# Expert gate and up products of a mixture-of-experts block: units of two k chunks by half a weight row over three PSUM banks, in place of four k chunks by a quarter row over two

**Trace summary.** The page is one execution under the profiler, slowest core; times in us unless marked ns, Lnnn a source line. Parts: engine busy times, 40 slices in busy tenths (PEclk is TensorE's granted clock), DMA queues, the critical chain, the costliest instruction groups (busy, mean ns, idle before and its releaser), DMA issues.

```text
span 1274.8 us, 19171 instructions
## 1 busy us (share of the span) xinstructions
PE 1247.1 (98%) x8001; PEld 1191.4 (93%) x8001; DVE 920.7 (72%) x614; ACT 793.0 (62%) x650; POOL 0.2 (0%) x4
## 2 busy tenths in 40 slices
PE   8999999999999999999999999999999999999995
PEld 7999999999999999899999989989989989989994
DVE  5556545445465578888878878879878888887885
ACT  5574444334565467777677767767767767766773
POOL 0000000000000000000000000000000000000000
PEclk9999999999998999999999999999999999999998
DMA  9644565553443659989999999999999999999991
GB/s 313 196 145 153 194 207 172 185 191 120 155 160 113 227 178 365 355 307 368 349 323 338 361 329 332 362 339 328 354 352 314 366 344 319 363 340 314 362 361 51
DMA packets 141649, 350.62 MB, mean 275 GB/s; under 512 B 6304, under 2 KB 66080, under 8 KB 133408
## 3 DMA queue, kind: packets, MB, share of 16 engines
q1 hardware_dynamic: 141600, 349.92, 77.4%
HBM read 348.85 MB, written 1.05 MB: 274 GB/s over the span
## 4 chain that ended last, share of the span: by engine, by line
PE 94%; DVE 2%; ACT 1%; SPq 1%; DMA 1%; issue 1%; DVEq 0%; ACTq 0%
PE ps L925 91%; PE ps L1248 2%; DMA raw<-in_w_in_dram 1%; PE ps L1012 1%; DVE wlo L577 0%; PE ps L1164 0%; ACT whi L324 0%; SPq L241 0%; PE ps L1041 0%; SPq L258 0%; ACT yb L351 0%; ACT pT L406 0%; PE ps L1073 0%; ACT z L387 0%; DVE xs L826 0%
## 5 line engine op out<-in xcount | busy, mean ns | idle before, releaser
L577 DVE TENSOR_TENSOR wlo<-raw,whi 128x2816 fp32r<-128x2816 f32 (+1 forms) x246 | 734.6, 2986 | 292.8 <-ACT whi L331 149.5
L324 ACT ACTIVATE whi<-raw 128x2816 fp32r<-128x2816 f32 x195 | 497.9, 2553 | 247.5 <-PE ps L925 247.5
L925 PE MATMUL ps<-whi,hThi 128*128 128x352 f32 (+1 forms) x1760 | 472.4, 316 | 1.1 <-ACT hThi L483 0.7
L925 PE MATMUL ps<-whi,hTlo 128*128 128x352 f32 (+1 forms) x1760 | 467.2, 313 | 0.0
L925 PE MATMUL ps<-wlo,hThi 128*128 128x352 f32 (+1 forms) x1760 | 466.6, 313 | 0.0
L925 PEld LDWEIGHTS ps<-whi,hThi 128*128 128x128 f32 x1760 | 318.9, 190 | 4.0 <-issue 1.7
L925 PEld LDWEIGHTS ps<-wlo,hThi 128*128 128x128 f32 x1760 | 319.9, 190 | 0.1
L925 PEld LDWEIGHTS ps<-whi,hTlo 128*128 128x128 f32 x1760 | 319.6, 190 | 0.0
L331 ACT ACTIVATE whi<-raw 128x2048 fp32r<-128x2048 f32 (+1 forms) x51 | 111.2, 2181 | 147.7 <-PE ps L925 140.6
L925 PE MATMUL ps<-whi,aThi 128*128 128x512 f32 (+1 forms) x560 | 171.1, 352 | 1.5 <-DVE aTlo L728 1.5
L925 PE MATMUL ps<-whi,aTlo 128*128 128x512 f32 (+1 forms) x560 | 168.4, 347 | 0.0
(11 more groups left out here) (143 smaller groups left out, 542.0 us busy)
## 6 DMA issues: line engine op xcount, KB each, us to landing
raw<-in_moe_w_gate_dram SPq DMA_DIRECT2D x64, 1408.0 KB, 8.2
raw<-in_moe_w_up_dram SPq DMA_DIRECT2D x64, 1408.0 KB, 8.3
raw<-in_moe_w_down_dram SPq DMA_DIRECT2D x64, 1408.0 KB, 8.1
raw<-in_w_in_dram SPq DMA_DIRECT2D x22, 1024.0 KB, 5.5
raw<-in_dense_w_gate_dram SPq DMA_DIRECT2D x8, 1408.0 KB, 6.0
raw<-in_dense_w_up_dram SPq DMA_DIRECT2D x8, 1408.0 KB, 6.0
raw<-in_dense_w_down_dram SPq DMA_DIRECT2D x8, 1408.0 KB, 6.3
raw<-in_w_out_dram SPq DMA_DIRECT2D x8, 1024.0 KB, 5.3
```

What stands on the lines that cost most here:

```text
L324: nc.scalar.activation(whi[:, s, first_part:], slot[:, first_part:], ACT.Copy).then_inc(hi_ready, 1)
L577: nc.vector.tensor_tensor(wlo[:, s, start:width], slot[:, start:width], whi[:, s, start:width].bitcast(f32), ALU.subtract).then_inc(lo_rea ...
L925: return nc.tensor.matmul(out_ap, lhsT, rhs, start=start, stop=stop)
```

**Starting point.**

| | before |
|---|---|
| median of the measured executions | 1271.07 us (1270.93 to 1278.26) |
| span of the profiled execution | 1274.8 us |
| PE busy | 1247.1 us (98%) |
| PEld busy | 1191.4 us (93%) |
| DVE busy | 920.7 us (72%) |
| ACT busy | 793.0 us (62%) |
| mean granted TensorE clock | 0.991 |
| moved by DMA | 350.62 MB, mean 275 GB/s |

**Task.**

```python
def moe_swiglu(h, w_router, w_gate, w_up, w_down):      # h [1, 256, 1024]
    ...                                                  # top 2 of 8 experts, softmax of their logits
    def expert_block(args):
        xb, e = args
        return (jax.nn.silu(xb @ w_gate[e]) * (xb @ w_up[e])) @ w_down[e]   # 1024 -> 2816 -> 1024
    ...                                                  # scatter back, weighted by the gates
```

**Change tried.** A gate or up unit becomes 2 k chunks of half the row (1408 columns each), cut in three PSUM banks of 470, 470 and 468 columns: 2 x 3 passes x 3 banks = 18 matmuls where there were 4 x 3 x 2 = 24, and as many columns. Gate of half a row uses banks 0 to 2, up banks 3 to 5. A half now takes four gate units and four up units. Silu and the multiplication with the up product are done per half of the row, each in two instructions (2 x 470 columns, 468 columns). Their places in the order move, and so do those of the activation transposes (six groups, one after each of units 8, 9, 10, 16, 17, 18; before, five groups after units 9, 10, 11, 16, 17). The rotating use of banks 6 and 7 gives way to fixed banks for the gather, the transposes and the combine, with their own semaphores. The four combine sums go to four banks, and TensorE waits for their additions after unit 27. The loads of gate and up weights read 2 runs of 1408 elements per partition where they read 4 of 704.

```diff
+FHALF = F // 2
+BANK_COLS = ((0, 470), (470, 470), (940, 468))
+A_BANK = (6, 7, 6, 0, 1, 2)
+G_BANK = (3, 4, 5, 3)
+C_BANK = ((4, 5), (3, 6))
+FIRST_PARTS = (0, 2, 1, 3)
...
+        def gate_psum(b, banks):
+            return ps[:, b:b + 2, 0:470] if banks == 2 else ps[:, b, 0:BANK_COLS[b][1]]
+
+        def up_psum(b, banks):
+            return ps[:, 3 + b:5 + b, 0:470] if banks == 2 else ps[:, 3 + b, 0:BANK_COLS[b][1]]
...
             def moe_loads(base, off, e):
                 for i in range(16):
-                    w = (moe_w_gate, moe_w_up)[(i % 4) // 2][0]
+                    w = (moe_w_gate, moe_w_up)[(i % 8) // 4][0]
                     src = w.rearrange("e (k p) n -> p e k n", p=P)[
-                        :, one(e), 4 * (i % 2):4 * (i % 2) + 4, (i // 4) * GC:(i // 4 + 1) * GC]
+                        :, one(e), 2 * (i % 4):2 * (i % 4) + 2, (i // 8) * FHALF:(i // 8 + 1) * FHALF]
...
 # ScalarE, one expert
-                    if i % 4 == 1 and i < 20:
-                        g = (i - 5) // 4
-                        act.wait_ge(unit_used, off + (base + 4 * g + 2))
-                        nc.scalar.activation(
-                            act_b[:, g * GC:(g + 1) * GC].rearrange("p (h n) -> p h n", h=2),
-                            ps[:, 0:2, 0:HC], ACT.Silu).then_inc(m_silu, 1)
                     if not (last and i >= U_EXPERT):
                         split(base + i, off, rounds, LAST_PART if last and i == U_EXPERT - 1 else 0)
...
+                    if i in (6, 14):
+                        act.wait_ge(unit_used, off + (base + i - 2))
+                        silu((i - 6) // 8, 0, 2)
+                    if i in (7, 15):
+                        silu((i - 7) // 8, 2, 1)
...
+                    if i in (11, 12, 13, 19, 20, 21):
+                        j = i - 11 if i < 19 else i - 16
+                        act.wait_ge(a_filled, k * 6 + (6 * k0 + j + 1))
+                        a_hi_part(j)
 # VectorE, one expert
+            def products(half, b, banks):
+                a = piece(act_h[half], b, banks)
+                nc.vector.tensor_tensor(a, up_psum(b, banks), a, ALU.mult).then_inc(m_mul, 1)
...
-                    if i in (6, 10, 14, 18):
-                        g = (i - 6) // 4
-                        dve.wait_ge(m_silu, k * 4 + (4 * k0 + g + 1))
-                        dve.wait_ge(unit_used, off + (base + 4 * g + 4))
-                        a = act_b[:, g * GC:(g + 1) * GC].rearrange("p (h n) -> p h n", h=2)
-                        nc.vector.tensor_tensor(a, ps[:, 2:4, 0:HC], a, ALU.mult).then_inc(m_mul, 1)
+                    if i in (10, 18):
+                        h = (i - 10) // 8
+                        dve.wait_ge(m_silu, k * 4 + (4 * k0 + 2 * h + 2))
+                        dve.wait_ge(unit_used, off + (base + i - 2))
+                        products(h, 0, 2)
+                        products(h, 2, 1)
 # TensorE, one unit
-            def block_unit(n, kh, bank, off=0):
+            def half_rows_unit(n, kk, bank, off=0):
 
                 s = n % RING
 
                 pe.wait_ge(lo_ready, off + (n + 1))
-                for k in range(4):
-                    kk = 4 * kh + k
-                    xh, xl = (h[:, kk, 0:P] for h in (hThi, hTlo))
-                    for lhsT, w, st, en in ((xh, whi, kk == 0, False), (xh, wlo, False, False), (xl, whi, False, kk == KD - 1)):
-                        for h in range(2):
-                            c0 = k * GC + h * HC
-                            ins = mm(ps[:, bank + h, 0:HC], lhsT, w[:, s, c0:c0 + HC], st, en)
+                for k in range(2):
+                    xh, xl = (h[:, 2 * kk + k, 0:P] for h in (hThi, hTlo))
+                    first, last = kk == 0 and k == 0, kk == 3 and k == 1
+                    for lhsT, w, st, en in ((xh, whi, first, False), (xh, wlo, False, False), (xl, whi, False, last)):
+                        for b, (c0, wd) in enumerate(BANK_COLS):
+                            ins = mm(ps[:, bank + b, 0:wd], lhsT, w[:, s, k * FHALF + c0:k * FHALF + c0 + wd], st, en)
                 ins.then_inc(unit_used, 1)
 # TensorE, one expert
-            def expert(base, off, uses, use_off, k, k0, last):
+            def expert(base, off, k, k0, last):
+                for i in range(4, 24 if last else 28):
+                    if i == 8:
+                        pe.wait_ge(m_silu, k * 4 + (4 * k0 + 2))
+                    if i == 12:
+                        pe.wait_ge(m_mul, k * 4 + (4 * k0 + 2))
                     if i == 16:
-
-                        for j in range(3):
-                            read(uses + 2 + j, use_off)
+                        pe.wait_ge(a_lo_done, k * 6 + (6 * k0 + 3))
+                    if i in (20, 21, 22):
+                        pe.wait_ge(a_lo_done, k * 6 + (6 * k0 + i - 16))
...
                     moe_unit(i, base, off, k0 // NE + 1 if last and i == U_EXPERT - 1 else None)
...
+                    if i == 8:
+                        pe.wait_ge(m_mul, k * 4 + (4 * k0 + 2))
+                        pe.wait_ge(selT_ready, k + (k0 + 1))
+                        a_columns(0)
                     if i == 9:
-                        pe.wait_ge(m_mul, k * 4 + (4 * k0 + 2))
+                        a_columns(1)
+                    if i == 10:
+                        pe.wait_ge(a_lo_done, k * 6 + (6 * k0 + 1))
+                        a_columns(2)
                     if i == 16:
                         pe.wait_ge(m_mul, k * 4 + (4 * k0 + 4))
...
+                    if i in (16, 17, 18):
+                        a_columns(i - 13)
...
+                    if i == 27:
+                        pe.wait_ge(c_added, k * 4 + (4 * k0 + 4))
```

More of the change, by code:

```diff
@@ L112, in build @@
         act_b = sb("act_b", [P, F])
+        act_h = [act_b[:, h * FHALF:(h + 1) * FHALF] for h in range(2)]
         dense_stack = ExitStack()
@@ L197, in build, with piece @@
         out_t = out[0].rearrange("(t p) d -> p t d", p=P)
-        def block_src(w, kh, g):
-            return w.rearrange("(k p) n -> p k n", p=P)[:, 4 * kh:4 * kh + 4, g * GC:(g + 1) * GC]
         def blk(slot_ap):
-            return slot_ap.rearrange("p (k n) -> p k n", k=4)
+            return slot_ap.rearrange("p (k n) -> p k n", k=2)
+        def piece(half_ap, b, banks=1):
+            c0, wd = BANK_COLS[b]
+            part = half_ap[:, c0:c0 + banks * wd]
+            return part.rearrange("p (j n) -> p j n", j=2) if banks == 2 else part
         @block.sync
@@ L481, in gather_copy, with silu @@
                 act.wait_ge(g_filled, count)
-                dst = (hThi, hTlo)[part // 2][:, 4 * (part % 2):4 * (part % 2) + 4, 0:P]
-                nc.scalar.activation(dst, ps[:, part, :].rearrange("p (k n) -> p k n", k=4),
+                dst = (hThi, hTlo)[part % 2][:, 4 * (part // 2):4 * (part // 2) + 4, 0:P]
+                nc.scalar.activation(dst, ps[:, G_BANK[part], :].rearrange("p (k n) -> p k n", k=4),
                                      ACT.Copy).then_inc(g_freed, 1)
-            def expert(base, off, rounds, uses, use_off, k, k0, last):
-                use = uses
-                for i in range(5, 29):
-                    if i % 4 == 1 and i < 20:
-                        g = (i - 5) // 4
-                        act.wait_ge(unit_used, off + (base + 4 * g + 2))
-                        nc.scalar.activation(
-                            act_b[:, g * GC:(g + 1) * GC].rearrange("p (h n) -> p h n", h=2),
-                            ps[:, 0:2, 0:HC], ACT.Silu).then_inc(m_silu, 1)
+            def silu(half, b, banks):
+                nc.scalar.activation(piece(act_h[half], b, banks), gate_psum(b, banks), ACT.Silu).then_inc(m_silu, 1)
@@ L495, in expert, with a_hi_part @@
+            def a_hi_part(j):
+                half, jj = divmod(j, 3)
+                m = min(4, FH - 4 * jj)
+                c0 = (half * FH + 4 * jj) * P
+                nc.scalar.activation(aThi[:, c0:c0 + m * P], ps[:, A_BANK[j], 0:m * P], ACT.Copy).then_inc(a_hi, 1)
+            def expert(base, off, rounds, k, k0, last):
+                for i in range(5, 29):
                     if not (last and i >= U_EXPERT):
                         split(base + i, off, rounds, LAST_PART if last and i == U_EXPERT - 1 else 0)
[L497 to L514, removed]
+                    if i in (6, 14):
+                        act.wait_ge(unit_used, off + (base + i - 2))
+                        silu((i - 6) // 8, 0, 2)
@@ L528, in experts @@
                         split(base + i)
-                for k in range(4):
-                    gather_copy(4 * NE * p + k + 1, k)
+                for k, part in enumerate(FIRST_PARTS):
+                    gather_copy(4 * NE * p + k + 1, part)
                 for i in range(3, 5):
@@ L535, in experts @@
                     nc.scalar.activation(small[:, 31:32], small[:, 30:31], ACT.Silu).then_inc(act_step, 1)
[L536 removed]
```

(119 more changed lines are left out.)

76 lines of the change are left out of this document (24 added, 52 removed).

**Effect.** About level: a run takes 0.41% less time than it did.

| | before | after |
|---|---|---|
| median (8 runs of each on the same chips) | 1272.53 us (1270.87 to 1278.26) | 1268.04 us (1265.2 to 1272.07) |
| ratio after to before, 95% interval | | 0.9959 [0.9942, 0.9975] |
| span of the profiled execution | 1274.8 us | 1266.1 us |
| PE busy, instructions | 1247.1 us, 8001 | 1239.3 us, 7233 |
| PEld busy | 1191.4 us | 1123.6 us |

The change makes the kernel 0.4% faster: about 5 us by the ratio, 4.5 us by the medians.

A forecast was written before the change was run, and what follows sets the result against it. TensorE was taken to bound the expert stage, so time changes only if it issues less or begins to wait. 1271.1 - 2.7 (units) + 0.4 (given back) gave about 1268.8 us, range 1263 to 1277 us.

The forecast's parts named there:

- a matmul has hardly a price of its own: Expert stage on TensorE: matmuls of 352 and of 512 columns both cost about 0.46 ns a column.
- its own line through the two lengths: Gate and up units: 0.215 us for 470 columns, so 3.86 us a unit against 3.88 us, 2.7 us in all.
- the sixth group of transposes: Activation transposes on TensorE: one group more gives back some tenths of a us in total, 0.4 in the sum.
- The close wait: Transposes behind unit 8: VectorE's half-row product takes about 1.7 us and ends about 0.3 us before unit 8 ends.
- the slower side: Late VectorE product holds TensorE 0.9 us at 16 places, or 470-column pieces stream slower: near 1285 us; over 1% slower: 0.09.

**Why the prediction was right, with its gain half too small.**

The forecast was 1268.8 us, no change beyond 1%; the changed kernel takes 1268.04 us, 0.9959 [0.9942, 0.9975] of the time before.

**Main cause.** TensorE bounds the expert stage, busy without a gap at a granted clock of 1.00, and it gets through the same columns sooner. 1408 columns in three matmuls of 470, 470 and 468 take 0.640 us in most rows; in four of 352 they took 2 x 0.3233 = 0.647 us. All gate and up matmuls of an expert together take 61.88 us where they took 62.42 us, and a whole expert takes 100.73 us where it took 101.21 us: 0.48 us less, 3.8 us over eight experts.

**That a matmul has hardly a price of its own: right only in part.** The forecast left the price aside in words, but its own line through the two lengths holds one of about 4 ns a matmul, and its whole gain comes from that. Kernels that differ in how 1408 columns are cut show about as much. The times are sums over an expert, from each gate or up matmul's start to the next matmul's start, in the profiled executions:

| columns of the matmuls, in order | matmuls | us |
|---|---|---|
| 352, 352, 352, 352 (the kernel before) | 384 | 62.42 |
| 384, 320, 384, 320 | 384 | 62.19 |
| 256, 256, 512, 384 | 376 | 63.29 |
| 256, 512, 256, 384 | 376 | 62.13 |
| 470, 470, 468 (the changed kernel) | 288 | 61.88 |
| 470, 470, 468, three passes bank by bank | 288 | 61.73 |
| 512, 512, 384 | 288 | 61.77 |

Each sum over 288 matmuls is smaller than each one over more. With the two pieces of 256 columns as one of 512, 88 fewer matmuls save 0.36 us, 4.1 ns each; against 470, 470 and 468 columns it is 2.8 ns each. At these prices the 96 matmuls that an expert has fewer now are 0.26 to 0.39 us of the 0.54 us; it is an estimate, as no run changed the number and left all lengths alone. The rest goes by the cut: 384 and 320 columns in place of 352 and 352 save 0.22 us with the same number of matmuls. Making the operands change at each of the 18 matmuls and not at each third cost nothing (an expert took 100.54 us).

What makes four pieces of 352 columns dear stays open, and it is not the lengths alone. In the changed kernel the 12 passes just ahead of the combine take 0.647 us and the others 0.640 us, with the same three pieces. In the kernel with 256, 512, 256 and 384 columns, too, a pass takes 0.640 us in some rows and 0.647 us in others. A price read from a few passes can be off by 1% for this reason.

In the Trainium skill, page "TensorE: Matmul & The Clock Gate", section "Back-to-back issue gap", the gap of isolated matmuls is the columns at 2.4 GHz plus 2.5 ns. As an estimate by that page it would be 149 ns for 352 columns and 198 ns for 470, where the streams here took 161.7 and 213.3 ns. By its 2.5 ns six matmuls fewer would save 15 ns a unit, where 40 ns was measured in regular rows. For streams the same section has 131 ns at 512 columns; here it was 233 ns, so this trace does not agree with either figure.

**The term that was mis-sized.** The prediction drew a line through 352 columns at 0.162 us and 512 at 0.2335 us and read 0.215 us for 470, so 3.86 us a unit and 2.7 us in all. The gain of a unit is a small difference of two sums of nearly 4 us: unrounded, the line gives 3.0 us in all, and 18 times its rounded 0.215 us would be 3.87 us a unit and give half of that. In regular rows a piece of 470 columns took 0.2133 us and a unit 3.84 us: 5.1 us in all (128 units of 0.040 us). An error of 1 ns in a spacing of 214 ns, taken 18 times, halved the gain. The 512 columns came from the down units; in gate and up passes cut as 512, 512 and 384 columns, 1408 columns took 0.640 us on average, where the line gives 0.643 us. A spacing is best taken from matmuls that stand in the same kind of row.

**What is given back: more than forecast, and for other reasons.** The prediction had 0.4 us for the sixth group of transposes. From 5.1 us down to 3.8 us it is 1.3 us in all, 0.16 us an expert. The sixth group has no part in it. Before, seven transposes in a row took 0.758 us; now four and three take 0.390 and 0.281 us, and the extra interruption makes one more matmul start 0.085 us late, so the sums agree within 0.01 us. Half of the 0.16 us is the 12 passes ahead of the combine, which take 0.647 us in place of 0.640 us. 0.05 us goes to the transposes behind unit 8, told below. Some 0.03 us is lost at the first pass behind each of four interruptions, which takes about 0.09 us more than a regular one, where it took 0.08 us more before.

**The close wait: met as forecast, but not free.** The product of half a row was forecast to take 1.7 us and to end 0.3 us ahead of the transposes. It takes 1.68 us and ends 0.20 us ahead. TensorE's windows show no idle time, so neither this wait nor the pieces at 470 and 940 columns made the slower side come true (the 16 x 0.9 us on top of 1268.8 us would have been 1283 us, where the prediction said near 1285 us). The four transposes behind unit 8 still take 0.445 us. With the pieces of 256, 256, 512 and 384 columns the product ended 0.38 us ahead of them and they took 0.39 us; with 512, 512 and 384 columns it ended 0.17 us ahead and they took 0.46 to 0.47 us in most experts. Behind unit 16, though, it ends 0.21 us ahead and four transposes take 0.40 us, so the time to spare is not all that counts. DMA, with runs twice as long, is busy for 0.92 to 0.94 of two windows of 50 us (0.93 to 0.97 before), and TensorE waits for none of it.

**What the prediction did not have.** Ahead of the last norm VectorE idled for 2.94 us in the kernel before and idles for 0.40 us in the changed one. There it jumps over the branch for large experts. With 32 waits more inside that branch, which is not taken, the changed kernel idled for 2.73 us again, and from the last combine matmul to the end took 12.3 us in place of 10.4 us. The change had made that part of the program another length, and the end takes 10.4 us where it took 12.6 us: 2.2 us of the gain is this. The Trainium skill, page "Runtime: NRT & Kernel Launch", section "Instruction fetch mechanics", says that a taken branch whose target is not in the two pages held must fetch the page first. The trace agrees: only the length of what is jumped over was changed, and a packet of an instruction queue falls into each of the three long idle times (2.6 to 2.9 us) and into none of the five short ones (0.4 us). The medians do not show it, 1267.65 us with the 32 waits and 1268.04 us without them; the lowest times do, at 1267.14 and 1265.20 us.

Together, 3.8 us and 2.2 us are 6.0 us, 0.0047 of the time, inside the interval of the ratio (0.0025 to 0.0058); the lowest of eight times each, 1270.87 and 1265.20 us, are 5.7 us apart. The forecast of 2.3 us is 0.0018 and lay below the interval. That the predicted time fell only 0.8 us from the measured one is in part luck: the reference moved up by 1.5 us, from 1271.07 to 1272.53 us, and the median of the changed kernel lies 2.8 us above its lowest time.

**What to carry to other kernels.**

On a TensorE that never waits, fewer and longer matmuls over the same columns gave 0.9% of their own time: look for idle time or extra columns first. Where the forecast is a difference of two long sums, take each spacing over dozens of matmuls of the same pass and from more than one place in the kernel, and ask how a nanosecond in it changes the answer. A change that moves the code of an engine can move the end by microseconds at a jump; look at what the engine does right behind a branch, before crediting the change.

**What the runs showed of the hardware.**

The order of the pieces within a pass can cost more than their number. With pieces of 256, 256, 512 and 384 columns, the first two in one bank, a pass took 0.660 us; in the order 256, 512, 256, 384 it took 0.640 to 0.647 us. In time it was 1276.98 us against 1266.79 us (one run), and 102.07 against 100.92 us an expert. Writing one PSUM bank several times in a row is not enough for this: with the three passes of each bank one after the other, pieces of 470 columns started 213.5 ns apart, and 213.7 ns in the changed kernel. Whether it takes short pieces, the same operands or both is not shown.

VectorE's idle time at its jump over a branch not taken was 2.6 to 2.9 us in three kernels and 0.4 us in the changed one and in the four variants of it that leave VectorE as many instructions; the length of what it jumps over was enough to switch between the two.
